# Filler products on TensorE in the first block, at each layer's head and inside the routing

### What does this kernel compute?

```python
for l in range(DEPTH):                       # DEPTH = 2
    hn = rms_norm(h, attn_norm[l])
    z = split_in(hn @ w_in[l])               # one combined input projection
    ...                                      # four token mixers o_a, o_b, o_c, o_d
    for i, o in enumerate((o_a, o_b, o_c, o_d)):
        gate = jax.nn.sigmoid(hn @ w_gate[l, i])
        merged = merged + gate * (o @ w_branch[l, i])
    h = h + merged @ w_out[l]
    h = h + hier_moe(rms_norm(h, ffn_norm[l]), ...)   # top-1 of 8 groups, top-2 of its 8 experts
return rms_norm(h, final_norm)
```

### Which lines change?

A helper issues `n` products of two constants (the identity and the causal mask, 256 columns, float32) into `psA`, whose result nobody reads. Ten are issued in the first block once its four loads have landed, ten in each layer after the small products that open it and ahead of the wait for hn, and sixteen in each layer between the place products of the first tile and the wait for the second tile's decision. Nothing else is changed.

```diff
+        def stay_busy(pe, n):
+
+            for _ in range(n):
+                pe.matmul(psA[:, 0:T], ident, C("causal"), start=True, stop=True)
+
         with nc.Block() as block:
+            @block.tensor
+            def _(pe):
+                pe.wait_ge(s_pre["dma"], 64)
+                stay_busy(pe, 10)
+
             @block.sync
...
                     g = G_use(pe, "bc")
                     pe.matmul(g[:, 0, 0:80], ones[0:1, :], row[0:1, :], start=True, stop=True).then_inc(S["g"], 1)
+                    stay_busy(pe, 10)
 
                     for t in range(NT):
                         pe.wait_ge(S["hn"], t + 1)
...
                     pe.matmul(place[:, 0:E], before, oh[:, 0, :], start=False, stop=False)
+                    stay_busy(pe, 16)
                     pe.wait_ge(S["oh"], 2)
                     pe.matmul(place, ones, less1.unsqueeze(1).broadcast_to([P, NT, E]), start=False, stop=False)
```

### What does the profiler show before the change?

The page is one execution under the profiler, slowest core; times in us unless marked ns, Lnnn a source line. Parts: engine busy times, 40 slices in busy tenths (PEclk is TensorE's granted clock), DMA queues, the critical chain, the costliest instruction groups (busy, mean ns, idle before and its releaser), DMA issues. The chain is left out here.

```text
span 1675.5 us, 17519 instructions
## 1 busy us (share of the span) xinstructions
PE 1463.3 (87%) x6370; PEld 731.6 (44%) x6370; DVE 546.2 (33%) x1008; ACT 414.4 (25%) x807; POOL 7.4 (0%) x20
## 2 busy tenths in 40 slices
PE   5987999898899888988779869998898898898886
PEld 4874776642222222222268658757222222222221
DVE  4353775741111111111144636677211111111111
ACT  3443544211111111111034425432211111111111
POOL 0000000000000000000000000000000000000000
PEclk9999999999999999999969989998999999999997
DMA  5535224199999999999335442334999999999990
GB/s 174 185 124 194 101 101 151 77 421 421 421 421 420 420 421 421 421 421 420 145 125 179 143 151 101 122 130 178 420 421 421 420 420 421 421 420 420 421 418 39
DMA packets 107800, 488.96 MB, mean 292 GB/s; under 512 B 16609, under 2 KB 24881, under 8 KB 58546
## 3 DMA queue, kind: packets, MB, share of 16 engines
q1 hardware_dynamic: 107698, 487.65, 72.7%
HBM read 486.57 MB, written 1.05 MB: 291 GB/s over the span
## 5 line engine op out<-in xcount | busy, mean ns | idle before, releaser
L981 PE MATMUL psA<-ew,xe 128*32 128x512 f32 x2048 | 486.3, 634 | 92.7 <-DMA ew<-in_moe_w_up 84.3
L981 PEld LDWEIGHTS psA<-ew,xe 128*32 128x32 f32 x2048 | 145.8, 115 | 432.9 <-issue 429.0
L1014 PE MATMUL psT<-ew,ptb 128*32 128x512 f32 x1024 | 232.1, 595 | 1.5 <-ACT ptb L1255 1.5
L1770 DVE SCALAR_TENSOR_TENSOR ptb<-ptb,psA 64x256 f32<-64x256 f32 x64 | 26.8, 419 | 510.2 <-ACT ptb L1249 510.2
L1361 DVE TENSOR_TENSOR a_lo<-ring,a_hi 128x2048 fp32r<-128x2048 f32 (+1 forms) x56 | 119.6, 2162 | 132.5 <-ACT a_hi L1088 132.5
L1249 ACT ACTIVATE ptb<-psA 64x256 f32<-64x256 f32 x64 | 24.2, 378 | 469.8 <-PE psA L981 469.8
L1782 DVE COPY ysb<-psT 64x512 f32<-64x512 f32 x64 | 44.1, 689 | 288.4 <-PE psT L1014 288.4
L1027 PE MATMUL psG<-ysb,share 128*128 128x512 f32 x256 | 126.4, 617 | 1.8 <-DVE ysb L1782 1.8
L1014 PEld LDWEIGHTS psT<-ew,ptb 128*32 128x32 f32 x1024 | 54.0, 109 | 167.6 <-issue 165.5
L1263 ACT ACTIVATE ysb<-psT 64x512 f32<-64x512 f32 x64 | 37.8, 591 | 326.3 <-PE psT L1014 326.3
L1088 ACT ACTIVATE a_hi<-ring 128x2048 fp32r<-128x2048 f32 (+1 forms) x56 | 99.5, 1806 | 52.9 <-DMA ring<-in_w_gate 30.2
(11 more groups left out here) (278 smaller groups left out, 1297.4 us busy)
## 6 DMA issues: line engine op xcount, KB each, us to landing
ew<-in_moe_w_gate SPq DMA_DIRECT2D x128, 1024.0 KB, 23.2
ew<-in_moe_w_up SPq DMA_DIRECT2D x128, 1024.0 KB, 25.4
ew<-in_moe_w_down SPq DMA_DIRECT2D x128, 1024.0 KB, 19.6
ring<-in_w_gate SPq DMA_DIRECT2D x32, 1024.0 KB, 5.3
ring<-in_w_in SPq DMA_DIRECT2D x20, 1024.0 KB, 5.1
ring<-in_w_branch SPq DMA_DIRECT2D x8, 1024.0 KB, 4.9
ring<-in_w_out SPq DMA_DIRECT2D x8, 1024.0 KB, 10.6
ring<-in_nsa_w_k SPq DMA_DIRECT2D x4, 1024.0 KB, 5.4
```

The costliest lines, as they stand in the source:

```text
L981: m = pe.matmul(psA[lo:lo + CAP, :], xe[:, h, x, c, :], w[x][:, :, c, :], start=(c == 0), stop=(c == KC - 1))
L1014: m = pe.matmul(psY[lo:lo + CAP, f, :], hidT[:, h, j, CAP * x:CAP * (x + 1)], w[x][:, j, 512 * f:512 * f + 512], start=(j == 0), stop=(j = ...
L1770: STT(out=th[a], in0=th[a], scalar=1.0, in1=psA[a, 0:DE], op0=ALU.add, op1=ALU.mult)\
```

### How long did it take before?

| | before |
|---|---|
| time, median of 3 | 1679.08 us |
| profiled execution, its time | 1677.34 us |
| profiled execution, its span | 1675.5 us |
| TensorE busy | 1463.3 us (87%) |
| VectorE busy | 546.2 us (33%) |
| ScalarE busy | 414.4 us (25%) |
| HBM read | 486.57 MB |
| mean granted TensorE clock | 0.942 |

### Faster or slower?

| | before | after |
|---|---|---|
| time, median of 19 runs each | 1679.08 us | 1681.33 us |
| lowest and highest | 1676.96 to 1680.08 us | 1679.13 to 1684.84 us |
| profiled execution, its span | 1675.5 us | 1677.3 us |
| mean granted TensorE clock | 0.942 | 0.946 |

What follows compares the result with a forecast made beforehand. The two layer heads were taken to decide: second head net 1.5 to 2 us later, first block about 2.5 us late, first head 0.5 to 1 us back, together +3 us; routing 0 us; 1679.1 + 3 = 1682 us, range 1674 to 1688.

Steps and rivals of the forecast that it cites:

- The price of a filler: All filler places: one 256-column f32 filler costs 0.46 us at full clock, about 0.9 us at half.
- The clock rises after four to six of them, and the transposes start 2.5 us late.: Second head: the clock rises inside the ten fillers, which fill a 4.13 us gap; transposes of hn about 2.5 us late.
- 0.5 to 1 us comes back in the transposes.: Second head: full clock after the fillers saves 0.5 to 1 us in the transposes of hn.
- The clock is lost among the thin products.: Second head: 84-column products waiting on VectorE lose the clock again, net 1.5 to 2 us later.
- The first block: 2.5 us late, and 0.5 to 1 us back in the first head.: First block: ten fillers end about 2.5 us after VectorE, holding back its end; first head regains 0.5 to 1 us.
- The routing costs nothing.: Routing: sixteen fillers beside weight transfers at DMA share 1.01; delay and better clock both hidden, 0 us.
- The way to the other side: Both heads: clock held through thin products saves some 6.5 us per head against 2.5 us delay, 1672 us; faster 0.28.

### Why was the prediction right?

The forecast was 1682 us, 3 us slower, "nearly no change"; measured were 1681.33 us and a ratio of 1.0015 (1.0008 to 1.0022).

**The main cause of the loss: the fillers outlast the waits that they fill, and the clock they buy is lost again before the work that needs it.** In the second head ten fillers stand in front of the transposes of hn, where TensorE had been idle 4.13 us; they take 6.03 us and put the transposes 1.83 us later in the head. The clock rises inside them, to 1.00, but is back at 0.50 four microseconds behind the start of the transposes, and the 84-column products that follow take 8.55 us as before. In the first block the ten fillers end at 15.53 us where VectorE had been done at 13.00, and the loop begins 2.30 us later. With the fillers of the first block and the heads alone, and none in the routing, the kernel took 1682.88 us against 1678.70 us (ratio 1.0025, 1.0015 to 1.0036); with twenty instead of ten in each of those places, and the routing's kept, it took 1695.54 us, 14.2 us more than the changed kernel for thirty more fillers, which at 0.44 us each make 13.1 us. That the clock was the missing gain was shown by six fillers more: with three in each of the two waits of 1.1 to 1.4 us among each layer's first thin products (those of the 84 columns), added to the whole change, the clock stayed at 1.00 through the thin products, and the kernel took 1671.90 us, 9.4 us less than the changed kernel and 6.8 us less than the kernel before.

Point by point:

- *The price of a filler*, put at 0.46 us at the full clock and 0.9 us at half, from the combining products. Measured: 8.74 us for twenty, 0.437 us each, at full. In the second head the window from 846 to 848 us holds five records at half clock, two to a filler, so some 0.86 us each. Right.
- *The clock rises after four to six of them, and the transposes start 2.5 us late.* In the changed kernel's second head the granted clock rose at about 849.0 us, 3.3 us or four fillers behind the first, and the transposes were 1.83 us late. Right in kind, 0.7 us too dear. It varies: with the routing's fillers taken out, the same ten took 7.58 us in the traced execution in place of 6.20, some seven of them at half clock. The Trainium skill, "TensorE: Matmul & The Clock Gate", section "Part 1: The HAM clock gate", says that the default state is throttled and that activity releases the throttle; the granted clock of 0.50 over the idle stretch and its rise inside the fillers agree, while the thin products, busy without a break for 8.55 us, stayed at 0.50.
- *0.5 to 1 us comes back in the transposes.* From their start to the first dense thin product it is 7.84 us before and 6.97 after: 0.87 us. Right.
- *The clock is lost among the thin products.* It was back at 0.50 by 856 us, and the dense thin products took 8.55 us, against 8.56 before. Right. A term that the sum did not have: three groups of wide products after them took 5.27 us in place of 4.37, 0.90 us more, since the clock rose later within them in this execution. With it the second head is 1.83 - 0.87 + 0.90 less 0.01, 1.85 us longer, inside the forecast of 1.5 to 2 us only because two errors cancel: the delay was put 0.7 us too high, and the 0.90 us was put at nothing.
- *The first block: 2.5 us late, and 0.5 to 1 us back in the first head.* Measured 2.30 us late and, at the fourth group of wide products, 1.65 us left: 0.65 us back. Right. The prediction spoke of both heads as what decides; in the first one the ten fillers ran at the full clock, which the first block's fillers had raised (4.58 us), and delayed the transposes by only 0.14 us, so that this head was 0.51 us shorter than before (24.91 us from its small product to the fourth wide group, against 25.42). The first block's fillers alone gave 1679.94 us, ratio 1.0011 (1.0002 to 1.0020): its clock is lost again in the 4.55 us until hn is there.
- *The routing costs nothing.* The second tile's place products of layer 1 came at 336.50 in place of 333.97 us, and the weight stream stayed at a DMA share of 1.01. The routing's sixteen fillers alone gave a ratio of 1.0007 (0.9998 to 1.0016), which leaves it open; thirty-two of them, 14.03 us a layer, gave 0.9997 (0.9988 to 1.0007), which settles it. Right. The better clock was worth nothing too: from 326 to 336 us it was 1.00 in place of 0.79. The mean of a whole execution shows it: 0.945 to 0.947 with the whole change, 0.938 to 0.942 with the routing's fillers taken out.
- *The way to the other side: the clock holds through the thin products, and the kernel ends at 1672 us.* It did not hold in the changed kernel. Made to hold, by the six fillers more, it ended at 1671.90 us. The path to it was not quite the one described: the thin products fell by 4.0 us in each head, to 4.5 us, but the first wide ones did not win the 1.6 us that was put down for them, because the clock fell at about 859 us just ahead of them. In the traces the two heads, each from its small product to the fourth wide group, are 3.95 and 4.46 us shorter than in the changed kernel, 8.4 us of the 9.4 measured; the remainder is within what single executions differ by. That 1671.90 is so near to 1672 is partly luck: two heads that win 6.5 us each and lose 2.5 us each give 1671.1 us, and 1673.6 us once the first block's 2.5 us are counted too; 1672 also lies outside the range of 1674 to 1688 us that was stated.

The added delays that the two traces show at the heads, 1.65 and 1.85 us, make 3.5 us; the medians differ by 2.25 us. So the terms of the forecast are a little larger than what was measured at the end, and that 1682 us came so near owes something to chance. What lies between is of the size by which clock dips elsewhere moved single executions (1.53 us in the mixers of layer 1 alone). It stays open whether the routing's fillers win a little back: the kernel without them was slower than the whole change, but the two intervals, 1.0015 to 1.0036 and 1.0008 to 1.0022, overlap, and the routing's fillers alone won nothing. No run has fewer fillers in the heads, or the six in the short waits without the ten ahead of them, so how few would do is not shown.

### What carries over to other kernels?

Size fillers by the wait that they fill, at the clock that they will run at: ten products of 0.44 us, some four of them at twice that price, do not fit into 4.1 us, and here each one over went to the end one for one. (That fewer of them would have gained was not measured.) Then ask whether the clock survives until the work that is to use it: here two waits of little over a microsecond among thin products lost it, and six small fillers in exactly those waits made of a change that cost 2.5 us one that saves 7. Behind the saturated weight stream of this kernel a better clock was worth nothing and the same fillers cost nothing, so look at the DMA share of the stage before either.

### What did the runs show of the hardware?

- The granted clock in these profiles is not to be trusted ahead of its first change. In the kernel before it reads 1.00 from the start to 100 us (0.61 from 100 to 104), while four thin products are issued every 0.85 us until 35 us, as at a granted 0.50 in the second head, against every 0.45 us where the clock was held:

```profile
32.79 1.06 PE L639 MATMUL psG<-a_hi,hn_hi 128*128 128x84 f32 x4
33.64 1.06 PE L639 MATMUL psG<-a_hi,hn_lo 128*128 128x84 f32 x4
```

```profile
30.35 0.62 PE L651 MATMUL psG<-a_hi,hn_hi 128*128 128x84 f32 x4
30.79 0.62 PE L651 MATMUL psG<-a_hi,hn_lo 128*128 128x84 f32 x4
```

  (first the kernel before, then the one with fillers in the short waits). The spacing of like products is the better clock here. It also means that the mean of 0.942 before the change is too high.
- A TensorE that is busy without a break did not always get or keep the full clock: the dense thin products, which follow one another without a wait, ran 8.55 us at 0.50 with a busy share of one, and where they began at 1.00 (854.73 us) it fell to 0.50 at about 859 us, at their end, without an idle gap.
- The same wait of 2.1 us in the mixers was followed by products that took 9.32 us in one execution and 7.79 us in another, by how soon the clock came back. Effects of 1 to 2 us can't be read from one trace of this kernel.
